# Fifteen condition columns processed earlier in a two-layer decoder trunk with gathered experts

### Which function is being tuned?

```python
cond = silu(c) @ w_cond + b_cond            # (16 vectors of 1024)
for i in range(2):
    m = cond[:, 6 * i:6 * i + 6]
    h = modulate(rmsnorm(x, norm_mix[i]), m[0], m[1])
    y = s5_mixer(h, ...) if i < 1 else window_attention(h, k_sh, v_sh, ...)
    x = x + m[2] * y
    h = modulate(rmsnorm(x, norm_ffn[i]), m[3], m[4])
    x = x + m[5] * peer(h, ...)
    if i == 0:
        k_sh, v_sh = shared_kv(x, kv_norm, cond[12], cond[13], w_kv, cos, sin)
return modulate(rmsnorm(x, final_norm), cond[14], cond[15])

def peer(h, w_q, sub_keys, u_tab, v_tab):   # 8 heads, 16 of 16384 experts each
    ...                                     # two top-16 searches give ids and gates
    act = gelu(einsum('td,tkd->tk', x, u_tab[ids])) * gates
    return einsum('tk,tkd->td', act, v_tab[ids])
```

### What was edited?

Of the 69 late columns, VectorE takes 8, 12, 12 and 8 instead of 5, 8, 8 and 4 at four points: after the search for groups 2, 3 and 4, and after the first keys are turned. It takes 15 fewer between that point and the ids of group 5. The order of the columns, their number and the 14 beside and behind the dots of group 5 stay. On the SyncE queue 15 loads stand ahead of the rows of `w_o` and `peer_q1` that came ahead of them before.

```diff
-PHASE_COLS = (0, 5, 8, 8, 4)
+PHASE_COLS = (0, 8, 12, 12, 8)
...
             load_columns(12)
             for i in range(len(LATE_ROWS)):
                 load_late(i)
-            load_columns(32)
+            load_columns(17)
...
             keys_turned(0, P, (s_kv, 1))
             late_columns(PHASE_COLS[SEEN - 1])
-            late_columns(3)
-            late_columns(3)
+            late_columns(2)
+            late_columns(2)
             half_out(SEEN - 1, SUM_BANKS, *summed(SEEN - 1))
...
             part_modulate(KVN, h_kv[:, :, 0:OWN], OWN, s_hkv)
-            late_columns(6)
+            late_columns(3)
             keys_turned(1, OWN, done("w_kv"))
...
-            late_columns(5)
-
-            late_columns(3)
+            late_columns(2)
+
+            late_columns(2)
             cond_bias(4)
             scales(FFN1)
             st.sync()
-            late_columns(5)
+            late_columns(2)
             half_out(SEEN, TOK_BANKS, *done("w_o"))
...
             part_modulate(FFN1, hT[:, :, window(SEEN)], OWN, s_hf)
-            late_columns(4)
+            late_columns(1)
             dve.wait_ge(s_pqt, 1)
```

### What does the profiler show before the change?

One profiled execution on the slowest core, in us unless ns is written; L12 is line 12 of the kernel. 1 busy time (PEld: TensorE's weight loads), 2 busy tenths in 40 slices (PEclk: granted clock), 3 DMA queues, 4 the chain that ended last, 5 costly groups with the idle time before them and its releaser, 6 DMA issues.

```text
span 1075.9 us, 10598 instructions; the slowest of 8 cores (992.4 to 1075.9 us)
## 1 busy us (share of the span) xinstructions
PE 569.0 (53%) x3778; PEld 283.4 (26%) x3778; DVE 635.0 (59%) x1404; ACT 137.5 (13%) x271; POOL 485.7 (45%) x401
## 2 busy tenths in 40 slices
PE   3579886777106940775046800766207766610297
PEld 1368776765102210211021200111102113310022
DVE  5895586364868057824758275920584436597811
ACT  2863111021101000100010000000000001110000
POOL 2010000000787678657867288752675400048870
PEclk9779757877557975798568855899657986655598
DMA  8734039999999999999999798999999996989994
GB/s 273 257 108 145 23 101 296 344 309 331 307 322 325 326 329 313 334 333 329 321 324 324 250 275 253 324 326 330 332 329 329 317 335 203 286 260 331 324 306 154
DMA packets 85012, 304.91 MB, mean 283 GB/s; under 512 B 10592, under 2 KB 11232, under 8 KB 84576
## 3 DMA queue, kind: packets, MB, share of 16 engines
q0 software_dynamic: 55296, 200.30, 57.7%
q1 hardware_dynamic: 28368, 102.17, 28.4%
q10 hardware_dynamic: 1296, 1.77, 0.6%
HBM read 305.12 MB, written 0.13 MB: 284 GB/s over the span
## 4 chain that ended last, share of the span: by engine, by line
DMA 36%; PE 26%; issue 16%; DVE 12%; POOL 7%; ACT 2%; ACTq 0%; POOLq 0%; SPq 0%; DVEq 0%
DMA big<-u_tab,big 18%; DMA big<-v_tab,big 12%; POOL big L613 7%; PE upper L1633 7%; PE lower L1435 4%; PE lower L1508 3%; PE inner L1520 2%; DMA ring<-w_glu 2%; PE lower L1677 2%; PE inner L1699 2%; DMA ring<-w_out 1%; PE upper L1553 1%; PE upper L1548 1%; DMA cond_late<-w_cond 1%; DVE pT_before L1202 1%
## 5 line engine op out<-in xcount | busy, mean ns | idle before, releaser
L1633 PE MATMUL upper<-big 128*32 128x512 f32 x768 | 278.3, 644 | 379.7 <-DVE big L1212 331.2
L613 POOL DMA_INDIRECT big<-u_tab,big x192 | 247.5, 1289 | 429.5 <-DVE big L1182 206.9
L613 POOL DMA_INDIRECT big<-v_tab,big x192 | 224.4, 1169 | 86.4 <-issue 49.4
L1202 DVE SCALAR_TENSOR_TENSOR big<-big 128x1024 bf16<-128x1024 f32 x96 | 117.5, 1224 | 169.8 <-DMA big<-u_tab,big 168.2
L1633 PEld LDWEIGHTS upper<-big 128*32 128x32 f32 x768 | 64.4, 115 | 579.8 <-DVE big L1212 332.1
L1202 DVE SCALAR_TENSOR_TENSOR pT_before<-big 128x1024 bf16<-128x1024 f32 x96 | 117.5, 1224 | 39.2 <-DMA big<-u_tab,big 38.1
L1435 PE MATMUL lower<-big,ring 128*128 128x160 f32 x384 | 71.1, 353 | 22.2 <-DMA ring<-w_glu 9.4
L1435 PEld LDWEIGHTS lower<-big,ring 128*128 128x128 f32 x384 | 66.3, 231 | 27.8 <-issue 19.2
L887 DVE SCALAR_TENSOR_TENSOR big<-big,c_row 128x1024 f32<-128x1024 f32 x38 | 45.4, 1220 | 11.0 <-DMA big<-w_cond 10.8
L887 DVE SCALAR_TENSOR_TENSOR cond_late<-cond_late,c_row 128x1024 f32<-128x1024 f32 x34 | 40.2, 1221 | 6.9 <-DMA cond_late<-w_cond 6.8
L793 ACT ACTIVATE act_gelu<-big 128x32 f32<-128x32 f32 x6 | 1.4, 229 | 303.4 <-DVE pT_before L1202 303.4
(11 more groups left out here) (281 smaller groups left out, 701.1 us busy)
## 6 DMA issues: line engine op xcount, KB each, us to landing
big<-w_cond SPq DMA_DIRECT2D x54, 512.0 KB, 11.4
cond_late<-w_cond SPq DMA_DIRECT2D x34, 512.0 KB, 10.9
cring<-w_cond SPq DMA_DIRECT2D x30, 512.0 KB, 11.0
ring<-w_in SPq DMA_DIRECT2D x8, 512.0 KB, 5.8
ring<-w_glu SPq DMA_DIRECT2D x8, 512.0 KB, 5.9
ring<-w_out SPq DMA_DIRECT2D x8, 512.0 KB, 14.3
ring<-peer_wq SPq DMA_DIRECT2D x8, 512.0 KB, 10.0
big<-peer_wq SPq DMA_DIRECT2D x8, 512.0 KB, 18.0
```

What stands on the lines that cost most here:

```text
L613: nc.gpsimd.indirect_dma_start(gathered[:, n % GATHERS], None, (U_TAB if table == "u" else V_TAB)[g // SEEN], bass.IndirectOffsetOnAxis(id ...
L1202: v.scalar_tensor_tensor(dump[count % 2], gathered[:, k], 1.0, h_tok[:, g % 2], ALU.mult, ALU.mult, accum_out=act_sum[:, g % 2, s:s + 1]). ...
L1633: done = mm(bank[SUM_BANKS[half]][part, :], spread[:, g % 2, s], gathered[:, k, half * 512:half * 512 + 512], start=s < QUAD, stop=s >= EX ...
```

### How fast was the old version?

| | us |
|---|---|
| median of 3 runs | 1078.98 (1076.27 to 1083.63) |
| time of the profiled execution | 1077.78 |
| its span on the slowest core (core 4) | 1075.9 |
| spans of cores 0 to 3 | 992.4 to 1028.7 |
| spans of cores 4 to 7 | 1068.0 to 1075.9 |
| busy: PE, DVE, ACT, POOL | 569.0, 635.0, 137.5, 485.7 |
| DMA in the chain that ended last | 36% of the span |

### What was predicted before the run?

The prediction took transfers to bound the kernel where the change acts, with room left on VectorE. It summed 1079 + 22 (moved loads) + 2 (group 2) - 2 (last chain) = 1101 us, range 1086 to 1113.

### Did it help?

The edit cost 1.7% of the run time.

| | before | after |
|---|---|---|
| median, us | 1080.81 (1076.27 to 1083.63) | 1097.16 (1093.49 to 1101.01) |
| ratio after / before | | 1.017, 95% interval 1.0124 to 1.0215 |
| spans of cores 4 to 7, us | 1068.0 to 1075.9 | 1089.2 to 1099.2 |
| wait of TensorE for `h_own` on core 4, us | 12.1 | 23.2 |

The kernel became 18 us slower by the ratio (1.7% of 1080.8; its interval: 13 to 23 us), which leaves out executions that ran slow on one die; the medians differ by 16 us. Core 4 is read here as before, though core 6 has the longest span after. The profiled execution after took 1101.01 us, the slowest of its four, so the differences that are read from the two traces add up to more, 22 us.

A forecast was written before the change was run, and what follows sets the result against it.

The forecast's parts named there:

- The direction and the size: Whole kernel: slower, 1101 us, with a chance of 0.82 for slower by over 1%.
- The moved loads: Gathering stages, before group 4's last V row is in: 51 columns come instead of 37, 14 x 1.59 = 22 us more.
- The stall in group 2: Group 2: four more columns ahead of h_own, 5 us and more, set against 11 us idle DMA time: +2 us together.
- The last chain: Last chain: little comes back, since transfers have slack and most columns stand in waits for PE; 1.7 us freed, -2 us.

### Why the number held while two of its steps did not

The main cause: the four columns added in group 2 delay `h_own`, the normalised own tokens, an input of the attention's query product that TensorE computes in the middle of group 2's V sum. TensorE waits there, in program order, with gathered rows behind it; GpSimd can't refill the 13 buffers and the transfers run dry. In the mean of cores 4 to 7 the wait grew from 11.1 to 23.2 us, and the period that holds it, from the start of group 2's V sum to that of group 3's, from 124.1 to 136.6 us: 12.5 us of the 22 us between the two profiled executions (18 us by the ratio of the runs). With `h_own` made ahead of the four columns and all loads as in the changed kernel, the ratio to before fell from 1.017 to 1.0077, 10 us of the 18, and the period was back at 122.7 us; delaying `h_own` alone in the kernel before, with no load moved, cost 14 us (1.0127).

- **The direction and the size.** 1101 us was forecast and 1097 us measured. That the sum was near is luck: its largest term was far too large and its second far too small.
- **The moved loads, 14 x 1.59 = 22 us: the count was wrong, not the price.** The forecast took 14 loads more into the gathering stages, each at full price. The price is right: 12 plain loads added to a full gather period made it 19.6 us longer, 1.63 us each. But the forecast counted the columns that come in and forgot the rows that leave. The SyncE queue sends in program order, so the 15 columns set ahead of the last 12 rows of `w_o` and `peer_q1`, each waiting for a slot, push these 12 rows out behind the last V sum. By the bytes that the plain loads moved, the gathering periods of groups 1 to 4 took 3.5 MB more, 7 loads and not 14. Three of them fell into a full stretch and cost 3.3 us (113.7 against 110.4 us in the period ahead of the one that holds `h_own`; 113.7 to 115.0 us in the three kernels with them, 109.1 to 111.6 us in the five without). Four fell into the period that holds `h_own` and cost nothing once the wait was taken away (122.7 us against 124.1), since its transfers had idle time. The next two periods moved as much as before and took as long (133.6 against 133.7 us, 65.6 against 65.3 us).
- **The stall in group 2, +2 us, was far too small: 12.5 us.** The wait and its mechanism were named, but only the work was priced, 4 x 1.2 = 5 us, and not the waiting of the columns for their loads, and it was set against idle time that the loads would fill. On core 4 `h_own` came 26.7 us after the first column instead of 13.6, of which 4.6 us is work; most of the rest is blocks that weren't there. Seven slots hold seven columns loaded ahead; the other five of the twelve were loaded while the burst ran and landed one every 3 to 4 us. And the idle time of the transfers in that period grows with this wait, so it could not be set against it: an estimate from the DMA share (0.91, 0.86 and 0.80, mean of cores 4 to 7) gives 12 us before, 20 us with the change, and 27 us when `h_own` alone was delayed.
- **The last chain, -2 us, is not shown.** Leaving all fifteen columns out of it, loads too, gave 2.3 us with an interval from 0 to 5 (0.9979, 0.9955 to 1.0002). The traces show no gain: from the last V sum of group 4 to the first gather of group 5 it took 76.3 us before, 76.4 us with the change and 76.0 us without the fifteen columns. That little would come was right: the columns stood in waits for TensorE, and with the change VectorE waits 8.50 us at the place where its columns used to end 1.7 us late.
- **What left the stretch of the last gathers.** With the 12 rows issued behind the last V sum in the kernel before, and nothing else changed but two column loads ahead of them, 2.4 MB fewer were moved in that period and it was 2.0 us shorter (63.3 against 65.3); the kernel was 4 us slower (1.0038, 1.0003 to 1.0073), as the columns of the last chain then waited for their loads.
- **The rest.** Moving the eleven columns other than group 2's cost 2 us (1.0019, 0.9982 to 1.0056). The kernel with `h_own` made first is 8 us (4 to 13) over the one before, and the trace finds 4.6 us of that in the period with three loads more; the remainder is spread in steps under 2 us and stays open.

The Trainium skill, in "DMA: Bandwidth & Descriptors", section "Issuing engines are not separate DMA queues", states that DMAs run on the same 16 engines and interleave whichever engine started them. The runs agree: loads from SyncE lengthened a stretch of GpSimd's gathers at their full price. The same page, section "Bandwidth", gives about 358 GB/s for a core when both cores of its memory domain stream; the full stretches of 25 us and more read here show 320 to 347 GB/s, below it.

### What carries over to other kernels?

Before moving work into an engine's idle time, ask what stands behind it in that engine's order, and who waits for that: half-idle VectorE still had one instruction on which the whole gather pipeline hung. Count moved loads per stage as a balance, with what the same queue pushes out, by the bytes moved in the stage and not by the loads issued in it, and price only those that enter a full stretch. A burst longer than its prefetch slots runs at the pace of loads, not of the work (26.7 us for twelve columns here, 13.6 us for eight).

### What did the runs show that was not expected?

Issues misled as a measure of load. In the stretch with the last gathers of group 4, 22 plain loads were issued before the change and 16 after it, and yet they moved about the same there (7.65 and 7.47 MB), because a load issued near the end lands some 20 us later, behind the stretch. With the 12 rows issued behind it, 10 loads and 5.24 MB remained. The 2.4 MB less gave back 2.0 us, where their price in a full stretch would be 7 us, and the DMA share fell from 0.97 to 0.88; why no more came back stays open. In contrast, 6.3 MB put into a stretch of steady gathering cost 19.6 us.
